# Encoder layer on eight cores: memory attention reordered, bias exponential in pieces, the w_f fold moved, first weights cast by VectorE and ScalarE

## What was changed

Six things change. The q, k and v weights are loaded as float32 by SyncE, in one queue with x, into two staging areas; VectorE casts one half and ScalarE the other. The exponential of a bias table is done in four pieces over four steps, and the memory query weights are loaded after the last bias table. The first two query projections of memory attention move to steps 62 and 64. Inside a round TensorE forms the scores before the next projection, and VectorE does the output multiply before the copy of the projection. The fold of w_f stands in the last two rounds and its results are stored by VectorE; the transform Z waits for them. The merge takes its branches in the order 0, 2, 1. Some PSUM banks are renumbered. In the diff, the first `cast_w` is ScalarE's, VectorE has the same for chunks 0:4 with `tensor_copy`; the last loop, over 19 rounds, is VectorE's.

```diff
-SUMS_AFTER = {1: 1, 5: 2, 9: 3, 15: 4, 17: 5, 21: 6, 24: 7, 27: 8, 30: 9, 33: 10, 36: 11, 39: 12, 42: 13, 45: 14, 48: 15, 51: 16}
+SUMS_AFTER = {1: 1, 7: 2, 10: 3, 15: 4, 17: 5, 21: 6, 24: 7, 27: 8, 30: 9, 33: 10, 36: 11, 39: 12, 42: 13, 45: 14, 48: 15, 51: 16}
+SQ_AFTER = {5: 2, 8: 3, 10: 4, **{i: n + 1 for i, n in SUMS_AFTER.items() if 4 <= n < NBLK - 1}}
+CAST_AFTER = {1: 1, 7: 2}
...
+        WORDER = ((2, 0), (1, 1), (0, 0))
+        wst = [regf(o, 4096).rearrange("p (k c) -> p k c", k=8) for o in (W0 + 22528, QT_OFF)]
...
+            def load_w(n):
+                wi, stage = WORDER[n]
+                e.dma_start(out=wst[stage][:, 0:4, :], in_=wqkv_d[wi][:, 0:4, :]).then_inc(d_wa[wi], 16)
+                e.dma_start(out=wst[stage][:, 4:8, :], in_=wqkv_d[wi][:, 4:8, :]).then_inc(d_wb[wi], 16)
+
+            load_w(0)
             for n in range(1, NBLK):
-                if n == 2:
-                    e.wait_ge(d_wqkv[2], 16)
...
+                if n == 1:
+                    load_w(1)
+                elif n == 2:
+                    e.wait_ge(v_cw, 1)
+                    e.wait_ge(a_cw, 1)
+                    load_w(2)
...
-            e.dma_start(out=wqkv[2], in_=wqkv_d[2]).then_inc(d_wqkv[2], 16)
-            e.wait_ge(d_x[1], 16)
-            e.dma_start(out=wqkv[1], in_=wqkv_d[1]).then_inc(d_wqkv[1], 16)
-            e.wait_ge(d_x[2], 16)
-            e.dma_start(out=wqkv[0], in_=wqkv_d[0]).then_inc(d_wqkv[0], 16)
-            e.wait_ge(d_wqkv[0], 16)
+            e.wait_ge(v_cw, 3)
+            e.wait_ge(a_cw, 3)
             e.dma_start(out=wkv, in_=wview(w_mem_kv)).then_inc(d_wkv, 16)
...
-                if hp == 2:
-                    e.wait_ge(v_qz, 8)
-                    e.dma_start(out=wmq, in_=wmq_d).then_inc(d_wmq, 16)
+            e.wait_ge(v_qz, 8)
+            e.dma_start(out=wmq, in_=wmq_d).then_inc(d_wmq, 16)
...
+            def fold_wf(q):
+                m, half = q // 2, q % 2
...
+                if q < 2:
+                    e.wait_ge(m_cp, 15 + q)
+                else:
+                    e.wait_ge(v_wf, q - 1)
+                for n, (g, i) in enumerate(FOLD[m]):
+                    ins = e.matmul(ps[5 + q % 2][:], lhsT=cwf[:, i, :], rhs=wf[:, g, half * 512:(half + 1) * 512], start=(n == 0), stop=(n == len(FOLD[m]) - 1))
+                ins.then_inc(p_wf, 1)
...
-                if s in (64, 65):
-                    query_projection(s - 64)
+                if s in (62, 64):
+                    query_projection((s - 62) // 2)
...
             for i in range(18):
-                if 2 <= i < 16:
-                    query_projection(i)
                 m, h = i - 2, (i - 2) // 4
                 if i >= 2:
                     e.wait_ge(v_mq, m + 1)
...
                     for c in range(2):
+                        e.matmul(ps[c][:], lhsT=kmT[:, h, c * 128:(c + 1) * 128], rhs=mqb[m % 2], start=True, stop=True).then_inc(p_ms, 1)
+                if 2 <= i < 16:
+                    query_projection(i)
+                if i >= 16:
+                    for q in (4 * (i - 16), 4 * (i - 16) + 1):
+                        fold_wf(q)
                 if 1 <= i < 17:
...
+                if i >= 16:
+                    for q in (4 * (i - 16) + 2, 4 * (i - 16) + 3):
+                        fold_wf(q)
...
                 if q == 0:
-                    e.wait_ge(m_cp, 16)
+                    e.wait_ge(v_wf, 8)
...
+            def cast_w(n):
+                wi, stage = WORDER[n]
+                e.wait_ge(d_wb[wi], 16)
+                e.activation(out=wqkv[wi][:, 4:8, :], in_=wst[stage][:, 4:8, :], func=AF.Copy).then_inc(a_cw, 1)
...
+            def bias_exp(hp, piece):
+                if piece == 0:
+                    e.wait_ge(d_nab[hp % 2], 16 * (hp // 2 + 1))
+                c = slice(*((0, 7), (7, 14), (14, 20), (20, 26))[piece])
+                e.activation(out=nab[hp % 2][:, c, :], in_=nab[hp % 2][:, c, :], func=AF.Exp).then_inc(a_nab, 1)
...
-                if s in (8, 28, 44):
-                    bias_exp({8: 1, 28: 2, 44: 3}[s])
+                if s // 16 < 3 and s % 16 >= 12:
+                    bias_exp(s // 16 + 1, s % 16 - 12)
...
             for i in range(19):
+                if i >= 3:
+                    m = i - 3
...
+                    e.tensor_tensor(out=omT[:, h, tb * 512:(tb + 1) * 512], in0=ps[3][:], in1=mtf[2 + m % 2], op=ALU.mult).then_inc(v_mo, 1)
                 if i < 16:
                     e.wait_ge(p_mq, i + 1)
...
+                    e.tensor_copy(out=mtq[i % 3], in_=ps[5 + i % 2][:]).then_inc(m_cp, 1)
+                if i >= 16:
+                    for q in {16: (0, 1), 17: (4, 5), 18: (6, 7)}[i]:
+                        store_wf(q)
                 if 1 <= i < 17:
...
+                if i == 16:
+                    store_wf(2)
+                    store_wf(3)
```

More of the change, by code:

```diff
@@ L229, in build @@
         d_xa = sem("d_xa")
-        d_wqkv = [sem("d_wqkv%d" % i) for i in range(3)]
+        d_wa, d_wb = [sem("d_wa%d" % i) for i in range(3)], [sem("d_wb%d" % i) for i in range(3)]
+        v_cw, a_cw = sem("v_cw"), sem("a_cw")
         d_wkv, d_wu = sem("d_wkv"), sem("d_wu")
@@ L260, in build, with z_bank, gate_banks @@
         ZUSE = [(0, 0, "a"), (1, 0, "v"), (2, 64, "v"), (2, 0, "v"), (3, 64, "a")]
+        def z_bank(q):
+            return ps[(q + 5) % 8]
+        BR = (0, 2, 1)
+        def gate_banks(idx):
+            return ps[(2 * idx + 1) % 8], ps[(2 * idx + 2) % 8]
         def z_taken(e, q):
@@ L380, in ff_bank, with out_bank, sums_bank @@
         def ff_bank(g):
-            return ps[(g + 2) % 8]
+            return ps[(g + 3) % 8]
+        def out_bank(w):
+            return ps[1 + w % 6]
+        def sums_bank(tb):
+            return ps[(7, 0)[tb % 2]]
         def merged_mul(idx):
@@ L411, in project @@
                 kind, a, b = it = ITEMS[i]
-                n = item_cols(it)
-                out = ps[i % 5][:, :n]
+                cols = item_cols(it)
+                out = ps[i % 5][:, :cols]
                 if i >= 5:
@@ L420, in project @@
                 else:
-                    e.wait_ge(d_wqkv["qkv".index(kind)], 16)
+                    n = "vkq".index(kind) + 1
+                    e.wait_ge(v_cw, n)
+                    if i > 0:
+                        e.wait_ge(a_cw, n)
                 for k in range(8):
@@ L424, in project @@
                         e.wait_ge(v_h, k + 1)
+                        if k == 4:
+                            e.wait_ge(a_cw, 1)
                     if kind == "v":
@@ L432, in project @@
                         w = wqkv["qkv".index(kind)][:, k, b * 128:(b + 1) * 128]
-                        ins = e.matmul(out, lhsT=w, rhs=h_rows(k, 8 * a, n // 64), start=(k == 0), stop=(k == 7))
+                        ins = e.matmul(out, lhsT=w, rhs=h_rows(k, 8 * a, cols // 64), start=(k == 0), stop=(k == 7))
                 ins.then_inc(p_it, 1)
@@ L494, in query_projection @@
                 h, tb = i // 4, i % 4
-                if i == 0:
-                    e.wait_ge(a_e, SB[64])
+                if i < 2:
+                    e.wait_ge(a_x, 31 + i)
                     e.wait_ge(d_wmq, 16)
-                if i >= 2:
+                else:
                     e.wait_ge(m_cp, i - 1)
                 for k in range(8):
-                    ins = e.matmul(ps[i % 2][:], lhsT=wmq[:, k, h * 128:(h + 1) * 128], rhs=h_rows(k, 8 * tb, 8), start=(k == 0), stop=(k == 7))
+                    ins = e.matmul(ps[5 + i % 2][:], lhsT=wmq[:, k, h * 128:(h + 1) * 128], rhs=h_rows(k, 8 * tb, 8), start=(k == 0), stop=(k == 7))
                 ins.then_inc(p_mq, 1)
+            def fold_wf(q):
+                m, half = q // 2, q % 2
+                if q == 0:
+                    e.wait_ge(d_wf, 16)
+                    e.wait_ge(d_cwf, 16)
+                if q < 2:
+                    e.wait_ge(m_cp, 15 + q)
+                else:
+                    e.wait_ge(v_wf, q - 1)
+                for n, (g, i) in enumerate(FOLD[m]):
+                    ins = e.matmul(ps[5 + q % 2][:], lhsT=cwf[:, i, :], rhs=wf[:, g, half * 512:(half + 1) * 512], start=(n == 0), stop=(n == len(FOLD[m]) - 1))
+                ins.then_inc(p_wf, 1)
             e.wait_ge(f_ln, NU1)
@@ L523, in tensor_prog @@
                     row_transform(s // 2)
+            e.wait_ge(a_e, SB[64])
             e.wait_ge(a_ot, 64)
@@ L549, in tensor_prog @@
                         e.wait_ge(a_me, 2 * m + c + 1)
-                        ins = e.matmul(ps[5][:], lhsT=vm[:, c, h * 128:(h + 1) * 128], rhs=pt[(2 * m + c) % 4], start=(c == 0), stop=(c == 1))
+                        ins = e.matmul(ps[3][:], lhsT=vm[:, c, h * 128:(h + 1) * 128], rhs=pt[(2 * m + c) % 4], start=(c == 0), stop=(c == 1))
                     ins.then_inc(p_mo, 1)
                     for c in range(2):
-                        ins = e.matmul(ps[6][:], lhsT=ones, rhs=pt[(2 * m + c) % 4], start=(c == 0), stop=(c == 1))
```

(76 more changed lines are left out.)

22 lines of the change are left out of this document (6 added, 16 removed).

## What the kernel has to compute

```python
h = rmsnorm(x, norm1_g); z = h @ w_in        # q,k,v | f_u | m_q | 3 gates
y_na  = neighbourhood_attention_2d(qa, ka, va, na_rpb) @ w_na_o   # 8 heads x 64, window 8x16
y_f   = fourier_mix(f_u) @ w_f               # real part of a 2-D DFT, 4 groups x 128
y_mem = memory_cross_attention(qm, km, vm) @ w_mem_o              # 4 heads x 128, 256 tokens
x = x + (gates[:,:,0]*y_na + gates[:,:,1]*y_f + gates[:,:,2]*y_mem) @ w_out
h2 = rmsnorm(x, norm2_g)
x = x + jnp.square(jax.nn.relu(h2 @ w_ff1)) @ w_ff2   # D 1024, SEQ 4096, BATCH 4, D_FF 4096
```

## Where the time went without the edit

| what | value |
|---|---|
| time, median of 3 runs | 1172.16 us (1171.58 to 1172.41) |
| profiled execution | 1170.61 us, span of its slowest core 1169.1 us |
| TensorE (PE) busy | 1091.0 us, 93% |
| VectorE (DVE), ScalarE (ACT) busy | 570.6 us, 545.0 us |
| PE busy in 0 to 39 us / 39 to 162 us | 13.87 / 115.24 us |
| PE busy in 162 to 325 / 325 to 396 us | 142.63 / 50.52 us |
| PE busy in 413 to 1169 us | 752.57 us |
| granted clock in 262 to 285 us / 325 to 396 us | 0.85 / 0.97 |
| one round of memory attention | 4.64 us (L550 starts at 340.75 and 345.39) |
| wait of the first gate projection behind the fold (L605 for ACT L806) | 0.84 us |
| ACT busy in 325 to 396 us | 52.35 us |
| 8 matmuls of a query projection (L501) in the chain | 1.73 us |

### One profiled run, no edit

The page is one execution under the profiler, slowest core; times in us unless marked ns, Lnnn a source line. Parts: engine busy times, 40 slices in busy tenths (PEclk is TensorE's granted clock), DMA queues, the critical chain, the costliest instruction groups (busy, mean ns, idle before and its releaser), DMA issues.

```text
span 1169.1 us, 18495 instructions; the slowest of 8 cores (1163.3 to 1169.1 us)
## 1 busy us (share of the span) xinstructions
PE 1091.0 (93%) x5854; PEld 532.5 (46%) x5854; DVE 570.6 (49%) x994; ACT 545.0 (47%) x973; POOL 41.5 (4%) x59
## 2 busy tenths in 40 slices
PE   2899998898877799999999999999999999999998
PEld 1344455665523544444444444444444444444443
DVE  1567866675634534444444457353433425161707
ACT  2688778877677632222222244524233342515060
POOL 0000000000022100000000000000000000000000
PEclk9999999998999899999999999999999999999999
DMA  8846631242290282212210280021303030303007
GB/s 183 192 141 211 174 76 35 51 74 49 49 227 18 73 144 37 37 36 37 37 37 1 85 204 1 1 44 29 68 5 72 1 73 1 73 1 73 1 1 288
DMA packets 27708, 85.86 MB, mean 73 GB/s; under 512 B 2528, under 2 KB 14944, under 8 KB 21600
## 3 DMA queue, kind: packets, MB, share of 16 engines
q0 software_dynamic: 7504, 40.11, 19.6%
q1 hardware_dynamic: 20112, 44.57, 11.8%
HBM read 110.10 MB, written 12.58 MB: 105 GB/s over the span
## 4 chain that ended last, share of the span: by engine, by line
PE 83%; issue 6%; ACT 4%; DVE 3%; DMA 3%; POOL 0%; ACTq 0%; DVEq 0%; SPq 0%; POOLq 0%
PE ps L676 19%; PE ps L664 19%; PE ps L605 14%; PE ps L641 5%; PE ps L614 5%; PE ps L453 3%; PE ps L426 2%; PE ps L611 2%; PE ps L433 2%; PE ps L501 2%; PE ps L471 2%; DMA arena<-nabias 1%; PE ps L484 1%; DMA arena<-xT 1%; ACT arena L757 1%
## 5 line engine op out<-in xcount | busy, mean ns | idle before, releaser
L1053 DVE TENSOR_TENSOR arena<-ps,arena 128x512 f32<-128x512 f32 x256 | 176.8, 692 | 255.7 <-PE ps L676 221.1
L664 PE MATMUL ps<-arena 128*128 128x512 bf16 x1024 | 222.6, 379 | 0.0
L676 PE MATMUL ps<-arena 128*128 128x512 bf16 x1024 | 222.3, 379 | 0.0
L850 ACT ACTIVATE arena<-ps 128x512 f32<-128x512 f32 x128 | 76.3, 596 | 242.6 <-PE ps L664 242.0
L605 PE MATMUL ps<-arena 128*128 128x512 bf16 x768 | 181.4, 379 | 0.8 <-ACT arena L806 0.8
L664 PEld LDWEIGHTS ps<-arena 128*128 128x128 bf16 x1024 | 100.4, 98 | 120.7
L676 PEld LDWEIGHTS ps<-arena 128*128 128x128 bf16 x1024 | 100.0, 98 | 121.0
L816 ACT ACTIVATE arena<-ps,vec 128x512 f32<-128x512 f32 x96 | 66.0, 688 | 179.5 <-PE ps L605 179.5
L1018 DVE TENSOR_TENSOR arena<-arena,ps 128x512 f32<-128x512 f32 x96 | 66.1, 688 | 137.0 <-PE ps L614 68.3
L605 PEld LDWEIGHTS ps<-arena 128*128 128x128 bf16 x768 | 75.1, 98 | 91.7 <-issue 1.3
L757 ACT ACTIVATE arena<-ps 128x512 bf16<-128x512 f32 (+1 forms) x184 | 86.0, 554 | 7.1 <-PE ps L471 6.5
(11 more groups left out here) (111 smaller groups left out, 951.5 us busy)
## 6 DMA issues: line engine op xcount, KB each, us to landing
arena<-xT SPq DMA_DIRECT2D x23, 1024.0 KB, 6.9
arena<-w_ff POOLq DMA_DIRECT2D x16, 1024.0 KB, 12.1
arena<-w_gate POOLq DMA_DIRECT2D x8, 1024.0 KB, 8.5
y<-arena SPq DMA_DIRECT2D x15, 512.0 KB, 2.9
xscratch<-arena SPq DMA_DIRECT2D x64, 64.0 KB, 2.0
arena<-xscratch SPq DMA_DIRECT2D x2, 2048.0 KB, 22.2
arena<-nabias POOLq DMA_DIRECT2D x4, 832.0 KB, 9.2
arena<-w_qkv POOLq DMA_DIRECT2D x3, 1024.0 KB, 14.5
```

What stands on the lines that cost most here:

```text
L664: ins = e.matmul(ff_bank(g)[:], lhsT=w1s[s][:, k, fc * 128:(fc + 1) * 128], rhs=h2T[:, k, tb * 512:(tb + 1) * 512], start=(k == 0), stop=( ...
L676: ins = e.matmul(ff_bank(g)[:], lhsT=w2s[s][:, fc, d * 128:(d + 1) * 128], rhs=aTs[s][:, fc, tb * 512:(tb + 1) * 512], start=(fc == 0), st ...
L850: e.activation(out=t, in_=ff_bank(48 * grp + i)[:], func=AF.Relu).then_inc(a_rl, 1)
L1053: e.tensor_tensor(out=x1[tb][:, d, :], in0=ff_bank(g)[:], in1=x1[tb][:, d, :], op=ALU.add).then_inc(v_f2, 1)
```

## On the chip

New time over old: 1.0221, so slower.

The changed kernel takes 1198.03 us (median of 6 runs, 1197.19 to 1199.41) against 1171.78 us for the kernel before: a ratio of 1.0221, 95% interval 1.0205 to 1.0237. It is 26 us slower, where 9 us faster was forecast. Executions that were disturbed in other ways than by the clock level told of here are left out of all comparisons.

The account below looks back on a forecast made before the run. TensorE was taken to bound the kernel, back to back after 413 us, so only earlier waits counted. Terms -5 -6 +7 -5.8 +3.5 -2.5 summed to -8.8, giving 1163 us, range 1147 to 1169.

Parts of the forecast that it names:

- Start, forecast -5 us: Kernel start: with weights queued behind the tokens, the first key projection comes several us sooner; the third weight's staging wait returns part; -5 us.
- The strongest case for a slower kernel: Start gains nothing because bytes limit it, bias gain halves, longer round lowers the clock: 1175 us; chance of slower 0.08.
- Memory attention, forecast +7 us: Memory attention rounds: output-multiply wait of 1.24 us goes, but square sum to next sum takes 5.0 us a round; +7 us.
- The low end: Bottom of the range, 1147 us: the memory attention round comes down near the 3.4 us that ScalarE is busy in one.
- Bias, forecast -6: Last bias table: loading it first and splitting its exponential removes TensorE's 4.25 us wait and the lower clock after; -6 us.
- early projections, -2.5 us: Ahead of memory attention: two early query projections fill TensorE's waits around 314 to 322 us; -2.5 us.
- Tail, forecast -5.8 +3.5: Tail: the fold leaves its place, -5.8 us; its last two stores follow the last output multiply and delay the position transform, +3.5.

## Review

### Why the prediction was wrong

**The main cause of the slowdown is the place of two pieces of work in their engines' programs, at 20 us each.** The rest of the change is 15.6 us faster than the kernel before.

**One is the new order inside a round of memory attention, 19.8 us.** With the start of the old kernel in place, the time was 1175.9 us with the scores ahead of the projection and 1156.1 us with the projection ahead of the scores; nothing else differed. The round was 4.64 us before, 5.30 after the change, and 4.08 with only the projection put first again. In the new order a ring closes: square sum, Ln and Exp on ScalarE, scaling on VectorE, scores, and then, because TensorE runs in its program's order, the next projection of 1.73 us before the next square sum. With the projection first, it runs while ScalarE and VectorE work.

**The other is one stop in the start, 20.4 us together on the cores that end last.** TensorE waited 7.0 us for the cast of the third weight. The load had ended by 40 us; the cast ran at 50 us because it stood behind the scaling of the third block in VectorE's program. Moving the cast two items earlier, with the same loads of tokens and weights ahead of it, took the time from 1198.9 to 1178.5 us on one chip. 6 to 7 us of it are the wait, seen on cores with full clock (about 1182 to 1176 us). The other 13 to 14 are a granted clock of 0.8125 for 160 us that followed the stop on two to eight cores, in 14 of 14 executions of the changed kernel over three sets of runs. With the cast moved, beside it on the same chip, no core had it in the seven executions of two kernels that are compared.

**The sum.** What remains of the change with both undone is -15.6 us (1156.1 against 1171.7). Add 19.8 for the score order, 1.1 for the new start without its stop (1157.2 against 1156.1 us, on two chips on which the kernel before agrees within 0.2 us), and 20.4 for the stop and its clock: +25.7, against +26.2 measured. With the scores first, the new start without its stop cost 2.2 us (1178.2 against 1175.9 us on one chip), so the terms hold to about 1 us.

Point by point:

- *Start, forecast -5 us.* Wrong, and this is the step that failed: the prediction held that the third weight would only wait for a staging area and so "give part back". With the stop and its clock the start cost about 21 us, so 26 of the 35 us by which the forecast missed are this term. The first key projection did come 2.9 us sooner, core 1 against core 1. The third weight was in its staging area by 40 us, before TensorE asked for it; what I did not do was place its cast among the items of VectorE's and ScalarE's programs. On core 1, which kept the full clock, the start cost 8.7 us. Even with the stop removed the new start gained nothing (1 to 2 us slower than the old one). What took back the 2.9 us is shown in part: with the cast moved, TensorE's waits for the squares that ScalarE forms of keys and queries are 9.2 us in all on core 1, 5.7 in the kernel before, and 1.1 us is a wait for ScalarE's cast of the first weight.
- *The lower clock* was in no term of the sum. The strongest case for a slower kernel named a lower clock, but behind the longer rounds, and put it at 1175 us.
- *Memory attention, forecast +7 us.* The mechanism was right: the projection in the ring of square sum and scores, 5.0 us a round forecast, 5.30 measured. The size was 9 us too small: from the first to the last square sum took 83.0 us and not 67.1, so +15.9. From square sum to scores took 3.14 us (380.46 to 383.60) and not 2.86, with a scaling of 0.85 us in place of 0.75 and a later start behind it; 0.30 us a round is 4.5 us. Another 3.5 us (83.0 less 15 rounds of 5.30) lie in rounds at a lower clock: at the pipeline's start TensorE idles 2.54 and 2.48 us, is at 0.50, and its first projection takes 3.62 us (7.3 us for the first round); a second stretch at 0.50 began 14 us after that one had ended. The mean clock in 325 to 360 us was 0.86. I worked out the round at full clock, though its waits were to grow.
- *The low end.* I gave it to the case in which the round nears the time ScalarE is busy in one, 3.4 us. That case needs the projection first, and even then the round is 4.08 us: TensorE's own work and its wait for the exponentials.
- *Bias, forecast -6, and early projections, -2.5 us.* The sum was right, by luck in its parts: from the start of neighbourhood attention to the first square sum took 152.8 us and not 161.4, so -8.6 together on core 1. No run separates them, but the trace does in part. The projections were to fill waits of TensorE ahead of memory attention; they ended 2.6 us sooner (318.5 and 321.2 us), and TensorE then waited 2.54 us in place of 1.74 for GpSimd's squares, which stand in its program behind the last attention output and the issue of three weight loads and began at the same time as before (321.93 and 321.79 us). So that term was worth about nothing, and the bias part, whose stall of 4.4 us on core 1 and whose clock of 0.85 in 262 to 285 us are both gone, nearly all of the 8.6.
- *Tail, forecast -5.8 +3.5.* Within 1.5 us: from the last square sum to the merge took 20.3 us in place of 21.3. The transform waited 2.25 us for the last two stores.

Bias, projections and tail thus sum to -9.6 us against a forecast of -10.8. The range failed on two terms: the start, 26 us with the stop and its clock, and the round, 9 us.

The Trainium skill, in "TensorE: Matmul & The Clock Gate", section "Seeing it yourself", tells of a peak-current limiter that takes a die to 13/16 of 2.4 GHz within about 5 to 20 us of a third core starting dense matmuls and holds it while the load lasts. The value agrees with the records here (0.8125), and so roughly does the start, 4 to 6 us after the clock's return. The rest does not: in several executions it took two cores of a die and left the other two at full clock; it ended after 160.4 to 161.5 us in the midst of dense work, and did not come back in the 750 us of back-to-back matmuls at the end.

What is open: whether the fall to half clock, the common start of all cores after it, or the coincidence with the loads that follow brings the level. The stop was taken away as a whole, and the load of the memory key and value weights moved with it. A fall to 0.50 alone is not enough: at the start of memory attention the clock falls again (mean 0.56 in 336 to 345 us on core 4), returns to 1.00 (345 to 355 us), and no stretch of 160 us at 0.8125 follows. Why one chip of the three tried did not show it was not tested, and on that chip it was the kernel with the projection put first that ran, not the changed kernel itself.

### What to carry to other kernels

In a software pipeline, follow each ring through every engine's program order and not only the wait that ends last now: moving the scores ahead put a 1.73 us projection into a ring that was otherwise 3.6 us long (3.14 from square sum to scores, 0.43 for the scores) and closed it at 5.30 us. It was not needed: with VectorE's new order alone and the projection first the 1.24 us wait is gone as well, and the round is 4.08 us. When a cast replaces a casting load, place it by the time its bytes land: here two items earlier in the order was worth 20 us, 7 for the wait and 13 for what the clock did behind it.

### What the runs showed of the hardware

- A third level of TensorE's clock, 0.8125 of full speed, held 160.4 to 161.5 us. Eight matmuls of 512 columns take 2.10 us from start to start in it and 1.73 at full clock. It came on pairs of cores (0 and 1, 2 and 3, and so on), not only on whole dies, and cost 13 to 16 us. It ended, and did not come back in the last 750 us, in which TensorE was busy for 746 us on core 4 at 0.98 to 1.00 of full speed.
- It came behind a 7 us stop of TensorE (4 of 4 executions on one chip) and not in the same kernel without the stop on the same chip (0 of 7, two kernels). One of three chips did not show it with the stop (0 of 4, with the projection put first). In the kernel before, one pair of cores had a mean clock of 0.96 in one of seven executions on the third chip.
- After 7 us of waiting the granted clock of TensorE was 0.50 and the first 8 matmuls of 512 columns took 3.47 us; at full clock they take 1.89.
